# Query projections with the weights standing, tokens' high and low parts side by side

**Profiler page.** The page is one execution under the profiler, slowest core; times in us unless marked ns, Lnnn a source line. Parts: engine busy times, 40 slices in busy tenths (PEclk is TensorE's granted clock), DMA queues, the critical chain, the costliest instruction groups (busy, mean ns, idle before and its releaser), DMA issues.

```text
span 954.2 us, 11801 instructions; the slowest of 8 cores (941.0 to 954.2 us)
## 1 busy us (share of the span) xinstructions
PE 841.5 (88%) x4067; PEld 528.7 (55%) x4067; DVE 542.5 (57%) x589; ACT 463.3 (49%) x486; POOL 30.9 (3%) x62
## 2 busy tenths in 40 slices
PE   6998989999999999889999969998787688787785
PEld 4787965777765555589756645444333234243252
DVE  4645676476568989787799866414224233234132
ACT  4644665435657888775676645413314223223131
POOL 0210000010000001010000000000000000000000
PEclk9899999999999999999999979999999998999998
DMA  9879689143169999999699999999999999999993
GB/s 245 270 258 318 240 288 299 66 124 109 51 214 343 325 336 342 348 338 326 247 320 340 341 347 338 340 336 347 340 345 343 336 344 342 341 335 344 328 348 144
DMA packets 44121, 278.73 MB, mean 292 GB/s; under 512 B 5436, under 2 KB 6524, under 8 KB 13392
## 3 DMA queue, kind: packets, MB, share of 16 engines
q1 hardware_dynamic: 39600, 263.73, 81.6%
q0 software_dynamic: 4464, 14.25, 4.9%
HBM read 277.39 MB, written 0.54 MB: 291 GB/s over the span
## 4 chain that ended last, share of the span: by engine, by line
PE 38%; DMA 29%; SPq 19%; DVE 5%; issue 5%; ACT 4%; ACTq 0%; DVEq 0%
PE ps L1180 37%; DMA raw<-w 29%; SPq L399 18%; DVE wlo L782 3%; ACT whi L447 3%; PE ps L1183 1%; SPq L396 1%; ACT wml L584 0%; SPq L384 0%; ACT L584 0%; ACT yT L771 0%; DVE st L1012 0%; DVE mixed L998 0%; DVE wml L909 0%; DVE x L1010 0%
## 5 line engine op out<-in xcount | busy, mean ns | idle before, releaser
L782 DVE TENSOR_TENSOR wlo<-raw,whi 128x2048 fp32r<-128x2048 f32 (+2 forms) x170 | 372.4, 2201 | 197.0 <-ACT whi L447 195.3
L447 ACT ACTIVATE whi<-raw 128x2048 fp32r<-128x2048 f32 (+2 forms) x170 | 312.0, 1842 | 231.6 <-DMA raw<-w 218.2
L1180 PE MATMUL ps<-raw,h_prod 128*64 128x512 f32 x344 | 84.5, 610 | 31.4 <-DMA raw<-w 31.4
L1180 PE MATMUL ps<-whi,x1T_hi 128*80 128x512 f32 (+1 forms) x176 | 74.2, 421 | 26.2 <-ACT whi L447 24.0
L1180 PE MATMUL ps<-whi,x_hi 128*80 128x512 f32 (+1 forms) x224 | 90.2, 403 | 6.2 <-ACT whi L447 6.2
L1180 PE MATMUL ps<-whi,x_lo 128*80 128x512 f32 (+1 forms) x224 | 88.0, 393 | 0.0
L1180 PE MATMUL ps<-raw,x_own 128*64 128x512 f32 (+1 forms) x352 | 80.1, 590 | 3.6 <-DMA raw<-w 3.6
L1180 PE MATMUL ps<-whi,x1T_lo 128*80 128x512 f32 (+1 forms) x176 | 72.9, 414 | 0.0
L1180 PEld LDWEIGHTS ps<-raw,h_prod 128*64 128x64 f32 x344 | 24.9, 137 | 81.4 <-issue 80.8
L1180 PE MATMUL ps<-wlo,x_hi 128*80 128x512 f32 (+1 forms) x224 | 61.5, 396 | 8.7 <-DVE wlo L782 8.6
L1180 PEld LDWEIGHTS ps<-whi,x1T_hi 128*80 128x80 f32 x176 | 28.2, 160 | 51.6 <-issue 40.6
(11 more groups left out here) (238 smaller groups left out, 1202.5 us busy)
## 6 DMA issues: line engine op xcount, KB each, us to landing
raw<-w SPq DMA_DIRECT2D x239, 1024.0 KB, 18.1
raw<-w SPq DMA_DIRECT2D x8, 768.0 KB, 30.9
raw<-w SPq DMA_DIRECT2D x16, 256.0 KB, 10.5
xT_raw<-xT POOLq DMA_DIRECT2D x8, 512.0 KB, 11.3
x_tok<-xtok POOLq DMA_DIRECT2D x16, 256.0 KB, 9.2
bias<-bias POOLq DMA_DIRECT2D x8, 160.0 KB, 4.4
wml<-a_dram POOLq DMA_DIRECT2D x4, 320.0 KB, 6.9
xk_raw<-xkey SPq DMA_DIRECT2D x2, 512.0 KB, 12.4
```

The source lines that it names most:

```text
L447: copy = lambda o, i, **kw: nc.scalar.activation(o, i, ACT.Copy, **kw)
L782: return tt(o, i, high.bitcast(F32), ALU.subtract)
L1180: return nc.tensor.matmul(o, a, b, start=start, stop=stop, skip_group_check=True)
```

**Starting point.**

- time, median of 3 runs (lowest to highest): 963.19 us (962.36 to 968.28)
- profiled execution: own time, span: 955.81 us, 954.2 us
- PE, PEld, DVE, ACT busy: 88%, 55%, 57%, 49% of the span
- chain that ended last: PE 38%, DMA 29%, SP queue 19%
- 79 to 100 us (attention keys and queries mixed): PE 18.59 of 21 us, DMA share 0.98
- 100 to 130 us (attention keys, first of the queries): PE 30.00 of 30 us, DMA share 0.65
- 130 to 146 us (attention queries, mLSTM queries): PE 13.55 of 16 us, DMA share 0.93
- 146 to 170 us (mLSTM queries, gates): PE 21.77 of 24 us, DMA share 0.90
- 194 to 270 us (mLSTM keys, attention): PE 76.00 of 76 us, DMA share 0.30
- 270 to 954 us (the rest): PE 590.35 of 684 us, DMA share 0.96

**Task.**

```python
hproj = x @ w_in[l]
na_qkv, ml_q, ml_k, ml_v, ml_o, ml_gates, merge_g = jnp.split(hproj, IN_SPLIT_POINTS, axis=-1)
y_na = neighborhood_attention(na_qkv[:, :, 0], na_qkv[:, :, 1], na_qkv[:, :, 2], na_rpb[l])   # q * d**-0.5
y_ml = mlstm_branch(ml_q, ml_k, ml_v, ml_o, ml_gates, ...)   # silu(dwconv_centred([q, k]))
g_na, g_ml = jnp.split(jax.nn.sigmoid(merge_g), 2, axis=-1)
mixed = g_na * (y_na @ w_branch_na[l]) + g_ml * (y_ml @ w_branch_ml[l])
x = layer_norm(DEEPNORM_ALPHA * x + mixed @ w_out[l], ln1_g[l], ln1_b[l])
f = conv_glu(x, ffn_w_up[l], ffn_conv_w[l], ffn_conv_b[l], ffn_w_down[l])
x = layer_norm(DEEPNORM_ALPHA * x + f, ln2_g[l], ln2_b[l])
```

**Patch.** The query tiles of both branches become standing tiles, one for each 128 features. High and low parts of the tokens lie side by side in one tensor, so that one matmul with a standing block of `whi` moves both (160 columns for the attention, 192 for the mLSTM), and one with `wlo` moves the high part alone (80 or 96). The two halves of the result are added by VectorE as it copies out of PSUM, the queries come out with features on the partitions, and the transposes go. The copies of queries and attention keys go from ScalarE to VectorE, the factor of the attention scores goes into the addition of the bias, and some buffers move.

```diff
+        x80_parts = sb("x80_parts", [P, KB, 2, T], 168, F32R)
+        x96_parts = sb("x96_parts", [P, KB, 2, T_Q], 136, F32R)
+        q_wide = sb("q_wide", [P, 8, T_Q], 148)
 @@ scalar
-            def q_out(c):
-                product(T_MLQ + 4 * c + 3)
-                act.wait_ge(s["nq_tr"], 1)
-                copy(q_tok[:, c * COLS:(c + 1) * COLS], ps[0:T_Q, c, :]).then_inc(s["q_tok_done"], 1)
-            def nk_out(j): ...
-            def nq_out(c): ...
-            def nq_columns(): ...
 @@ vector
+            def nk_out(j):
+                product(NAK_TILES[j])
+                nc.vector.tensor_copy(nkT[:, j, :], ps[:, 6 + j % 2, 0:KEYS]).then_inc(s["nk_done"], 1)
+            def nq_out(j):
+                product(NAQ_TILES[j])
+                nc.vector.tensor_reduce(nqT[:, j, :], halves_of(ps[:, j % 2, 0:2 * T]), AX.X, ALU.add).then_inc(s["nq_done"], 1)
+            def q_out(j):
+                product(T_MLQ + j)
+                nc.vector.tensor_reduce(q_wide[:, j, :], halves_of(ps[:, j % 2, 0:2 * T_Q]), AX.X, ALU.add).then_inc(s["q_wide_done"], 1)
-                tt(t, ps[0:T, 2:4, 0:KEYS], full(bias[pr % 4]), ALU.add).then_inc(s["s_read"], 1)
+                stt(t, ps[0:T, 2:4, 0:KEYS], NA_D ** -0.5, full(bias[pr % 4]), ALU.mult, ALU.add).then_inc(s["s_read"], 1)
+            for j in range(8):
+                put(NAK_TILES[j], nk_out, j)
+                put(NAQ_TILES[j], nq_out, j)
+                put(T_MLQ + j, q_out, j)
 @@ tensor
-            def q_transposes(): ...
-            def nq_transposes(): ...
+            def standing_parts(n, bank, count, high, parts):
+                hi_ready(n)
+                for k in range(KB):
+                    mm(ps[:, bank, 0:2 * count], part(whi, n, k, P, 0, P), parts(k), start=k == 0)
+                lo_ready(n)
+                for k in range(KB):
+                    last = mm(ps[:, bank, 0:count], part(wlo, n, k, P, 0, P), high(k), stop=k == KB - 1)
+                last.then_inc(s["w_used"], 1)
-                    c, k4 = divmod(NAQ_TILES.index(n), QT)
-                    moving(n, [(ps[0:T, c, :], all_t)], x80_hi, x80_lo, 4 * k4, 4, COLS, k4 == 0, k4 == 3)
+                    j = NAQ_TILES.index(n)
+                    if j >= 2:
+                        pe.wait_ge(s["nq_done"], j - 1)
+                    standing_parts(n, j % 2, T, run_hi, run_parts)
-            for c in range(2):
-                pe.wait_ge(s["nq_tok_done"], c + 1)
-                for k4 in range(QT):
-                    ...
-                    moving(n, [(ps[0:T_Q, c, :], slice(0, T_Q))], x96_hi, x96_lo, 4 * k4, 4, COLS, k4 == 0, k4 == 3)
+            pe.wait_ge(s["x96_lo_done"], 1)
             for j in range(8):
-                pe.wait_ge(s["q_tok_done"], 2)
-                if j >= 2:
-                    pe.wait_ge(s["k_conv"], j - 1)
+                pe.wait_ge(s["nq_done"], 7 + j) if j < 2 else pe.wait_ge(s["q_wide_done"], j - 1)
+                standing_parts(T_MLQ + j, j % 2, T_Q, wide_hi, wide_parts)
+                then(T_MLQ + j)
+            for j in range(8):
+                pe.wait_ge(s["q_wide_done"], 7 + j) if j < 2 else pe.wait_ge(s["k_conv"], j - 1)
                 standing(T_MLK + j, ps[:, j % 2, :], xT_hi, xT_lo)
 @@ weight tiles
-    columns(T_MLQ, part(C_MLQ))
+    standing(range(T_MLQ, T_MLQ + 8), part(C_MLQ))
-    columns(None, part(C_NAQ), at=NAQ_TILES)
+    standing(NAQ_TILES, part(C_NAQ))
```

More of the change, by code:

```diff
@@ L269, in build_program @@
         xk_lo = sb("xk_lo", [P, KB, KEYS], 152, F32R)
[L270 to L273, removed]
+        x80_parts = sb("x80_parts", [P, KB, 2, T], 168, F32R)
+        x80_raw = sb("x80_raw", [P, KB, T], 32)
+        x96_parts = sb("x96_parts", [P, KB, 2, T_Q], 136, F32R)
         x96_raw = sb("x96_raw", [P, KB, T_Q], 198)
-        x96_lo = sb("x96_lo", [P, KB, T_Q], 142, F32R)
         wg_parts = sb("wg_parts", [P, KB, 8 * ML_H], 38, F32R)
@@ L282, in build_program @@
         qT = sb("qT", [P, 8, T], 200.5)
-        q_tok = sb("q_tok", [T_Q, W_BR], 32)
-        nq_tok = sb("nq_tok", [T, W_BR], 32)
+        q_wide = sb("q_wide", [P, 8, T_Q], 148)
         nqT = sb("nqT", [P, 8, T], 178)
@@ L301, in build_program @@
         k_cv = sb("k_cv", [P, S], 36)
-        k_sig = sb("k_sig", [P, S], 32)
+        k_sig = sb("k_sig", [P, S], 38)
         mlmask = sb("mlmask_s", [T, 2, S], 156)
@@ L352, in build_program @@
         s = {n: sem(n) for n in """w_hi_done w_lo_done w_used par_in x80_in x96_in x96_hi_done x96_lo_done x80_hi_done x80_lo_done
-            xk_hi_done xk_lo_done xT_hi_done xT_lo_done wg_hi_done wg_lo_done q_tok_done q_tr q_conv_a q_conv q_sig_done
-            nv_done nk_done nq_tok_done nq_tr nq_done zeros_done g_ps g_parts_done g_sum g16_done g_rows neg_fx log_fx rows_done a_out f_tr f_tok_done
+            xk_hi_done xk_lo_done xT_hi_done xT_lo_done wg_hi_done wg_lo_done q_wide_done q_conv_a q_conv q_sig_done
+            nv_done nk_done nq_done zeros_done g_ps g_parts_done g_sum g16_done g_rows neg_fx log_fx rows_done a_out f_tr f_tok_done
             f_own_ps f_done k_conv_a k_conv k_sig_done k_done s_ps s_read smax_done p_exp p_done p_tr pT_done pv_ps yna_hi_done
@@ L471, in product, with x96_high @@
                 act.wait_ge(s["w_used"], n + 1)
-            def x96(n):
-                cs = slice(8 * n, 8 * n + 8)
+            def x96_high():
                 act.wait_ge(s["x96_in"], 16)
                 product(NAK_TILES[-1])
-                copy(x96_hi[:, cs, :], x96_raw[:, cs, :]).then_inc(s["x96_hi_done"], 1)
+                copy(x96_parts[:, :, 0, :], x96_raw[:, :, :]).then_inc(s["x96_hi_done"], 1)
             def x80():
                 act.wait_ge(s["x80_in"], 16)
-                copy(x80_hi[:, :, :], x80_raw[:, :, :]).then_inc(s["x80_hi_done"], 1)
+                copy(x80_parts[:, :, 0, :], x80_raw[:, :, :]).then_inc(s["x80_hi_done"], 1)
             def gate_weights():
@@ L494, in xT @@
                 copy(xT_hi[:, 2 * n:2 * n + 2, :], xT_raw[:, 2 * n:2 * n + 2, :]).then_inc(s["xT_hi_done"], 1)
-            def q_out(c):
-                product(T_MLQ + 4 * c + 3)
-                act.wait_ge(s["nq_tr"], 1)
-                copy(q_tok[:, c * COLS:(c + 1) * COLS], ps[0:T_Q, c, :]).then_inc(s["q_tok_done"], 1)
             def q_conv(c):
                 act.wait_ge(s["par_in"], PAR_DONE)
-                act.wait_ge(s["q_tr"], c + 1)
+                act.wait_ge(s["q_wide_done"], 4 * c + 4)
                 for b in range(4 * c, 4 * c + 4):
-                    src = runs(ps[:, 6 + c, (b % 4) * T_Q:(b % 4 + 1) * T_Q])[:, :, 1:1 + RUN]
+                    src = runs(q_wide[:, b, :])[:, :, 1:1 + RUN]
                     last = nc.scalar.activation(runs(q_cv[:, b, :]), src, ACT.Identity, scale=mlpar[:, b, 1:2], bias=mlpar[:, b, 3:4])
@@ L516, in nv_out @@
                 copy(nv[:, :, c * COLS:(c + 1) * COLS], ps[:, 2 + 2 * c:4 + 2 * c, :]).then_inc(s["nv_done"], 1)
[L518 to L528, removed]
             link = Link(act, s["link_act"])
@@ L549, in k_sigmoid @@
                 act.wait_ge(s["k_conv"], j + 1)
-                if j == 0:
-                    act.wait_ge(s["q_tr"], 2)
                 nc.scalar.activation(k_sig[:, :], k_cv[:, :], ACT.Sigmoid).then_inc(s["k_sig_done"], 1)
@@ L682, in _ @@
                 put(T_NAV + 4 * c + 3, nv_out, c)
[L683 to L688, removed]
+            put(NAQ_TILES[5], x96_high)
             put(T_MLK - 1, gate_parts)
@@ L776, in _ @@
         def _(dve):
+            halves_of = lambda ap: ap.rearrange("p (a t) -> p t a", a=2)
             tt, stt, ts = nc.vector.tensor_tensor, nc.vector.scalar_tensor_tensor, nc.vector.tensor_scalar
@@ L796, in product, with x96_low @@
                 dve.wait_ge(s["w_used"], n + 1)
[L798 to L801, removed]
+            def x96_low():
+                dve.wait_ge(s["x96_hi_done"], 1)
+                low(x96_parts[:, :, 1, :], x96_raw[:, :, :], x96_parts[:, :, 0, :]).then_inc(s["x96_lo_done"], 1)
             def x80():
                 dve.wait_ge(s["x80_hi_done"], 1)
-                low(x80_lo[:, :, :], x80_raw[:, :, :], x80_hi[:, :, :]).then_inc(s["x80_lo_done"], 1)
+                low(x80_parts[:, :, 1, :], x80_raw[:, :, :], x80_parts[:, :, 0, :]).then_inc(s["x80_lo_done"], 1)
+            def nk_out(j):
[7 more added lines that the diff above has]
+                nc.vector.tensor_reduce(q_wide[:, j, :], halves_of(ps[:, j % 2, 0:2 * T_Q]), AX.X, ALU.add).then_inc(s["q_wide_done"], 1)
             def gate_weights():
@@ L825, in q_conv @@
                     dve.wait_ge(s["q_conv"], c)
-                wide = ps[:, 6 + c, 0:4 * T_Q].rearrange("p (b r j) -> p b r j", b=4, r=ROWS)
+                wide = q_wide[:, 4 * c:4 * c + 4, :].rearrange("p b (r j) -> p b r j", r=ROWS)
                 for n, tap in enumerate((0, 2)):
@@ L1072, in _ @@
                 put(T_NAK + XT_STEP * n, xT, n)
-            for c in range(2):
-                put(NAQ_TILES[5 + c], x96, c)
```

(43 more changed lines are left out.)

**Outcome.** The kernel now needs 3.9% more time.

The changed kernel takes 1000.07 us in the median, the kernel before 963.28 us: slower by 3.87% (ratio 1.0387, 95% interval 1.0339 to 1.0435), about 37 us. All ratios here leave out disturbed executions; the profiled execution of one experiment (mLSTM queries put back) had one die disturbed, and its rows are taken from the other die.

The account below looks back on a forecast made before the run. The prediction took the weight-tile stream and TensorE to bind in turn, with DMA the limit from about 270 us. Twelve later tiles with VectorE's sums +8, first four +3, transposes -2: about +9 us, giving 972 us, range 960 to 1005.

Parts of the forecast that it names:

- Bound by weights and TensorE in turn, a delay passes on whole: Query stretch: weight stream and TensorE bind in turn; a delay at the start of the mLSTM keys reaches the end whole.
- Fewer columns save nothing: Query tiles: narrower matmuls stay 0.12 us apart, so 32 take 3.84 us a tile, 1.1 us more.
- that the weight load is what sets the pace: Query tiles: the full 128 by 128 weight load of each matmul, not its columns, sets the 0.12 us.
- The rival with one chance in five: Query tiles: narrow operands run at full fp32 rate, some 7 us a tile, ending near 1028 us; chance one in five.
- The sum, +9 us: Whole kernel: +8 us for twelve tiles with VectorE's sums, +3 for the first four, -2 for transposes; net about +9.
- the 2 us for VectorE's sums: Query tiles after 122 us: VectorE's new sums, behind its 2.3 us split in program order, add about 2 us.
- The first four query tiles: First four query tiles: most of their extra time hides in waits for weights, leaving +3 us.
- 0.12 us apart: Pace of key-tile matmuls with the same load and 256 columns, 16 in 1.92 us, taken over for the query tiles.
- Its term for the twelve tiles behind 122 us, 46 us: Twelve query tiles after 122 us: 46 us at 3.84 us a tile, against 40 us before.
- 972 us: Whole kernel: predicted time, with a net change of about +9 us.
- The upper bound of 1005 us: Whole kernel: top of the predicted range, 960 to 1005 us.
- slower by over 1%, the likeliest of the three outcomes: Whole kernel: chance 0.53, against 0.43 for within 1% and 0.04 for faster by over 1%.

**Why the prediction missed the size.**

**The main cause.** TensorE ran the narrow query tiles at half its clock. In the mLSTM query tiles the granted clock was 0.50 (1.2 GHz) for 50 to 55 us on all eight cores of the profiled execution, while the row of TensorE was full; a tile took 6.82 us in place of 3.6 us at full clock. With nothing changed but the low-weight matmuls of these eight tiles, from 96 to 192 columns, the end of the query stretch came back from 202.5 to 177.3 us and the kernel from 3.87% slower to 1.36% slower. That is 25 us at the end of the query stretch and 24 of the 37 us of time. Of the rest, some 11 us stayed with every query matmul widened to 256 columns and the clock at 1.00 throughout: a tile then costs 3.78 us, against the 2.76 us of its 12 matmuls of 512 columns before, 16 us on sixteen tiles, of which part lies in waits that were there before. The split of these 11 us is worked out from rows, not isolated by a run.

**Bound by weights and TensorE in turn, a delay passes on whole: right.** The shift at the end of the query stretch was 34.7 us, that of the time 37 us; with every query matmul at 256 columns 9.2 us there and 11 us in the time.

**Fewer columns save nothing: right; that the weight load is what sets the pace was not tested.** Sixteen took 1.75 to 1.83 us with 160 columns and 1.75 us with 80, 0.109 to 0.114 us each against the forecast 0.12; with 256 columns 0.118. No run changed the width of the loads. The Trainium skill, page "TensorE: Matmul & The Clock Gate", section "LDWEIGHTS (loading the stationary operand)", has a weight load last its columns over 1.2, 107 ns for 128. The 109 ns between starts are near that, but only at full clock: at the 1.2 GHz level the starts were 213 ns apart, and the rows of the loads themselves, which overlap, show 192 ns at full clock and 333 ns at half. The measurement decides. The rival with one chance in five, that a narrow fp32r operand runs at the rate of full fp32 (a tile of some 7 us, 1028 us in all), did not occur, though 6.82 us a tile looks like it: narrow attention tiles took 3.50 us at full clock, and with 192 columns in place of 96 in the low-weight matmuls an mLSTM tile took 3.6 us.

**The sum, +9 us: near for a kernel whose clock holds, partly by luck.** At 256 columns, where the clock stayed 1.00 on all cores, the matmuls ran at the assumed pace and the ratio was 1.0114, 11 us. There the twelve tiles behind the last key tile took about 8 us longer than before, as forecast, but the 2 us for VectorE's sums were not in it: the waits of TensorE between 124 and 170 us fell from 1.9 to 4.7 us a core before to 0 to 1.3 us. The first four query tiles cost about 1 us (the last key tile ended at 121.9 us in the mean of the cores, 120.6 before), where 3 were forecast. The attention queries alone (mLSTM queries put back) cost 0.66%, 6 us.

**The failed step.** The sum took "0.12 us apart" from key tiles that move 256 columns and used it for tiles with 160 and 80, 192 and 96, as if the clock were given. Its term for the twelve tiles behind 122 us, 46 us, was the one mis-sized: in the changed kernel twelve tiles took about 69 us on core 3 (124.62 to 193.95), of which the eight of the mLSTM took 53. What was wrong with it is the clock of the last eight of these tiles, not the number or the width of the matmuls. The clock does not appear in the forecast at all, neither as a term nor as a rival, so 972 us was the time of a kernel whose clock holds. The upper bound of 1005 us was drawn for other reasons, so it is luck that the range takes in the 1000 us; and that the kernel came out slower by over 1%, the likeliest of the three outcomes, rests largely on the same unforeseen cause, as without it the loss is 1.14%, hardly over that line.

**What makes the clock fall, and what keeps it down.** A wait can let the clock fall among wide matmuls too, but these bring it back within microseconds. Before the change the query stretch had waits of TensorE of up to 1.81 us among tiles of 256 and 512 columns, all at clock 1.00. Later in the same execution, on core 3, a wait of 2.27 us stood before a fall, and matmuls of 320 columns were back at full clock some 3.5 us later (timeline and windows):

```profile
408.11 1.12 PE L1180 MATMUL ps<-wlo,x_hi 128*80 128x512 f32 x4 [2.27 <-DVE wlo L782]
409.06 0.31 PE L1180 MATMUL ps<-aT_hi,xs_hi 128*128 128x320 f32 x1
...
409.00:413.00 4.00, 4.00 (x18) 3.96 (x18) 4.00 (x3) 1.93 (x4) 0.54 (x1) 0.57 1.00 335
413.00:417.00 4.00, 4.00 (x31) 3.88 (x30) 3.18 (x4) 4.00 (x5) 0.54 (x1) 1.00 0.99 344
```

Narrow tiles alone do not always make it fall: with the attention queries put back, two cores ran all mLSTM tiles at 1.00 and the other six fell behind a wait of about 1 us, 1.74% in all. What sets the narrow tiles apart is the way back. In the changed kernel and in that one, no core of a profiled execution whose clock had fallen in these tiles regained it before matmuls of 512 columns came. With 192 columns in every mLSTM matmul it came back within a tile or two. Making the waits shorter, 0.4 to 1.0 us, changed nothing in the time (ratio 1.0367). The Trainium skill, page "TensorE: Matmul & The Clock Gate", section "What's actually happening", has a monitor set the clock by how busy the array has been. The two levels agree with the rows; whether the rule does, these rows cannot say: the busy row stood at 28.00 of 28 us in windows with clock 0.50, but it counts each matmul up to a modelled end and does not show how full the array was. The Trainium skill, page "TensorE: Matmul & The Clock Gate", section "HAM oscillation — how this bites in real kernels", has idle gaps as the cause of a fall. Every fall of the changed kernel stood behind a gap of 0.2 to 1.6 us, but gaps of up to 1.81 us among wide tiles made none, so the gap alone does not decide. Whether a short wait is needed at all for the fall stays open.

**Not a cause.** VectorE's sums cost waits of TensorE of 0.2 to 1.6 us, but all its waits between 124 and 170 us came to 0.2 to 1.8 us a core, less than the 1.9 to 4.7 us before the change; and with the copies of the keys back on ScalarE the time did not move. The DMA was no limit in the slow stretch: its share was 0.47 from 142 to 170 us on core 3, against 0.95 from 142 to 166 us before the change.

**What to carry to other kernels.**

When a matmul becomes narrower behind the same full weight load, moving fewer columns may save nothing (here 0.109 us at 80 columns, 0.118 us at 256); before such a change count matmuls with their loads, not columns. Look at the granted clock stage by stage, not only at busy time: a row of TensorE that is full can be full at 1.2 GHz, and a stretch of short matmuls can turn a 1% loss into 4%. If narrow matmuls are unavoidable, spare columns moved along can pay: here a tile with them took 3.6 to 3.8 us in place of 3.5 to 3.6 us at full clock, against 6.8 us at half.

**What the runs showed of the hardware.**

- The pace of fp32r matmuls with a 128 by 128 load each was 0.109 us at 80 columns, 0.109 to 0.114 at 160 and 0.118 at 256, at full clock; 0.209 us at 96 and 0.218 us at 192 columns at the 1.2 GHz level. The rows of these loads show 192 ns at full clock and 333 ns at half; they overlap.
- The clock fell in the midst of running matmuls, within 2 us behind a wait of 0.2 to 1.6 us, and stayed low for 50 us and more with the row of TensorE full. 192 columns in every matmul brought it back in 3 to 7 us, 512 columns in about 2.5 us on core 3 and 4 us on core 7; 192 and 96 in turn did in no profiled execution.
- Among matmuls of 256 and 320 columns a wait of 2.0 or 2.3 us also stood before a fall, and the clock was back within some 3.5 us (the kernel with the attention queries put back, core 1 at 93 us; the kernel before, core 3 at 409 us).
- The cores of one execution part ways: with the mLSTM tiles alone narrow, the end of the query stretch lay between 170.7 and 197.8 us, by whether and where the clock fell. So do executions: in one of four the changed kernel kept the clock on three cores.
